# The last MLP chunk's weights kept raw for two readers, in a prompt and sample decoder step

## The chip, the cores and the metric

One core of a Trainium2 chip runs the whole step as one launch. The metric is the device time of one execution in microseconds; three executions were timed, and one more was recorded by the profiler.

## The reference, cut to what matters

A one-layer decoder handles a prompt (512 tokens, width 1024) and a sample (8 sequences of 4 tokens against a paged cache). Both go through the same weights:

```python
def layer_out(x, attn, pool, mods, w_out, norm_mlp, w_up, w_down):
    _, _, g1, sh2, sc2, g2 = mods
    x = x + g1 * (jnp.concatenate([attn, pool], axis=-1) @ w_out)
    h = rms_norm(x, norm_mlp) * (1 + sc2) + sh2
    return x + g2 * (jnp.square(jax.nn.relu(h @ w_up)) @ w_down)
```

`w_up` is 1024 x 4096 and `w_down` 4096 x 1024, all in float32. A final RMSNorm gives the outputs. The sample's attention reads its cache page by page, 32 pages of keys and values for each of the 8 sequences.

## The kernel before, in words

The hidden width of 4096 is cut into 8 chunks of 512 (`N_CH`). For the prompt, a chunk is four "up" products (`up`, L1939) and eight "down" products (`down`, L1958). Each product is done in three passes with operands split into a high and a low part: ScalarE copies a raw weight quarter (128 partitions x 1024, 512 KB) into its high part (`up_high` L875, `down_high` L981), GpSimd subtracts to get the low part (`weights_low` L715), and PE multiplies (`three_pass` L1688, recorded at L1587). Both parts of a quarter live in W's slots 2 and 3; the raw quarter is loaded into the place where its low part will be, so a load has to wait until PE has used the quarter before it.

The prompt's chunks 0 to 7 run one after the other, and PE interleaves them with the attention of sequence i + 1 (`weigh_values`, L1980) and the key scores of i + 2. Values come through a ring of four slots in W's slot 1, keys through one in the lower half of rw; SP issues the loads in a fixed order (`section`, L549), waiting for PE or VectorE where a buffer must come free.

After the last sequence the sample's own 32 tokens are pushed through w_out and all 8 chunks of the MLP with unsplit weights ("the tail"). The pieces are 2 MB each and are loaded by `load_tail(n)` (L577): n = 0, 1 are the two halves of w_out, n = 2 + 2i and 3 + 2i the up and down weights of the sample's i-th chunk. Six buffers hold them: 0 is mixT, 1 is W's slot 0, 2 the lower half of rw, 3 W's slot 1, 4 hT, 5 the upper half of rw. hT and the upper half of rw carry the prompt's activations until the last up product of the last chunk is done. `TAIL_AT` says which buffer a piece takes. SP's program (L587 to L627) issues the pieces in order, each behind a wait for the use that frees its buffer, with the prompt's last quarters in between. As SP works strictly in order, a wait holds back everything after it.

PE's program for the end stands at L2169 to L2209: the prompt's last chunk (`LAST` = 7) is interleaved with `sample_out`, `sample_up(i)` and `sample_down(i)`. Between an up and a down product of the sample stand a fold on PE (`fold_up`, L2133, transposes at L2136), a relu on ScalarE (`sample_relu`, L1042, at L1047) and a square on VectorE. ScalarE's order for the end is written out at L1050 to L1067:

```python
            hidden(LAST, 3)
            sample_relu(1)
            down_high(LAST, 2)
            sample_relu(2)
            down_high(LAST, 3)
            for i in range(3, N_CH):
                sample_relu(i)
```

GpSimd's order for it is `back(LAST - 1)` and `front(LAST)` (L735 to L754): the last two steps are the low parts of the down quarters 2 and 3. At the end `final_rows` and `final_norm` write the prompt's rows, SP stores them behind piece 17 (L628), and the sample's result follows its last down product.

Of the kernel before, what the change touches and what calls it, by code (L numbers as in the profile page):

```python
# [17 lines left out]
ALU = mybir.AluOpType  # L18
ACT = mybir.ActivationFunctionType
AX = mybir.AxisListType  # L20

P = 128
D = 1024
FT = D // P
S = 512
TT = S // P
DB, DT = 8, 4
# [3 lines left out]
HP = AW // P  # L31
# [7 lines left out]
BLOCKS = 16  # L39
# [8 lines left out]
PIECE = 512  # L48
SLOTS = 4
# [80 lines left out]
def decoder_step(nc, x_prompt, x_sample, cache_k, cache_v, state_pool, page_table, c_prompt, c_sample, w_ada, b_ada,  # L130
# [4 lines left out]
    with ctx:  # L135
# [21 lines left out]
        h_lo, g_hi, g_lo, rw_split, W_split, first_hi = shared("_split", F32R, ctx)  # L157
# [136 lines left out]
        w_landed = [sem(f"w_landed{i}") for i in range(4)]  # L294
        quarter_landed = [sem(f"quarter_landed{i}") for i in range(4)]
        tail_landed = [sem(f"tail_landed{i}") for i in range(6)]
# [3 lines left out]
        v_used = sem("v_used")  # L300
# [29 lines left out]
        up_ps, relu_ev, sqr_ev, dn_ps, dn_ev = sems("up_ps relu_ev sqr_ev dn_ps dn_ev")  # L330
        h2_norm, h2_raw, h2_high, g_high, g_low = sems("h2_norm h2_raw h2_high g_high g_low")
        w_high, w_low = sems("w_high w_low")
# [4 lines left out]
        sup_ps, srelu, ssqr, sdn_ps, xs_done = sems("sup_ps srelu ssqr sdn_ps xs_done")  # L337
# [9 lines left out]
        wup_d = w_up.rearrange("l (k p) n -> (l p) k n", p=P)  # L347
        wdown_d = w_down.rearrange("l (c k p) n -> (l c) p k n", p=P, k=PIECE // P)
# [13 lines left out]
        PRE_SLOT = [0, 1, 2, 0, 1, 0, 2, 0, 3, 2, 1, 0, 1, 0, 1, 0]  # L362
# [4 lines left out]
        RAW, HIGH = 2, 3  # L367
        PARTS = 4
        N_CH = FF // PIECE
# [17 lines left out]
        LAST = DB - 1  # L387
# [3 lines left out]
        def block_landed(b, j):  # L391
# [5 lines left out]
        tail_slots = [mixT[:, :, :].rearrange("p a b -> p (a b)"), W[:, 0, :], rw[:, 0:4096], W[:, 1, :],  # L397
                      hT[:, :, :].rearrange("p a b -> p (a b)"), rw[:, 4096:8192]]

        TAIL_AT = (0, 1, 2, 3, 0, 1, 2, 3, 4, 5, 0, 1, 2, 3, 4, 5, 0, 1)  # L400

        N_TAIL = 2 + 2 * N_CH

        def tail_lands(n):

            return tail_landed[TAIL_AT[n]], 16 * TAIL_AT[:n + 1].count(TAIL_AT[n])


        def tail_slot(n, cols=PIECE):
# [6 lines left out]
        def up_quarter(b, q):  # L416
            return OUT_QUARTERS + 2 * PARTS * b + q

        def down_quarter(b, q):
            return OUT_QUARTERS + 2 * PARTS * b + PARTS + q  # L420
# [6 lines left out]

        def rows_part(slot, q, memory=W):
            return memory[:, slot, 1024 * q:1024 * q + 1024]

        def split_slot(s, cols=PIECE):
            return W_split[:, s, :].rearrange("p (k n) -> p k n", n=cols)
# [18 lines left out]
        def _(sp):  # L451
# [62 lines left out]
            def load_values(b, j, first=False):  # L514

                load_block(cv, v_ring, v_landed, b, j, None if first else (v_used, BLOCKS * b + j - SLOTS + 1))

            def load_up(b, q):

                sp.dma_start(up_part(q), wup_d[:, :, bass.ds(b * PIECE + q * P, P)]).then_inc(quarter_landed[q], 16)  # L520

            def load_down(b, q):

                sp.dma_start(down_part(q), wdown_d[bass.ds(b, 1), :, :, 2 * q * P:2 * (q + 1) * P]
                             .rearrange("a p k n -> (a p) k n")).then_inc(quarter_landed[q], 16)
# [9 lines left out]
            for m in range(FT):  # L535
                for n in range(4 * m, 4 * m + 4):
                    b, j = (SLOTS + n) // BLOCKS, (SLOTS + n) % BLOCKS
# [37 lines left out]
            sp.dma_start(nfb, bass.AP(norm_final.tensor, 0, [[0, P], [1, D]])).then_inc(nf_in, 16)  # L575

            def load_tail(n):  # L577
                i = n // 2 - 1
                if n < 2:
                    src, dst = wout_d[:, :, n * PIECE:(n + 1) * PIECE], tail_slot(n)  # L580
                elif n % 2 == 0:
                    src, dst = wup_d[:, :, i * PIECE:(i + 1) * PIECE], tail_slot(n)
                else:
                    src, dst = wdown_d[i, :, :, :], tail_slot(n, D)
                sp.dma_start(dst, src).then_inc(tail_landed[TAIL_AT[n]], 16)

            load_tail(0)  # L587
            for u in range(UNITS):
                section(LAST - 2, u, keys=u < 2)
                if u == 5:  # L590
                    sp.wait_ge(kt_ev, PAGES * DB)
                    load_tail(2)
                    sp.wait_ge(qk, UNITS * DB)
                    load_tail(1)
            sp.wait_ge(up_ps, HP * LAST)
            load_down(LAST - 1, 3)
            for j in range(2, 4):
                load_values(LAST, j)
            for q in range(PARTS):
                if q < PARTS - 1:  # L600
                    for j in range(4 * q + 4, 4 * q + 8):
                        load_values(LAST, j)
                sp.wait_ge(dn_ps, FT * (LAST - 1) + 2 * q + 2)
                load_up(LAST, q)
            sp.wait_ge(v_used, BLOCKS * DB)
            load_tail(3)
            sp.wait_ge(so_ps, 1)
            load_tail(4)
            sp.wait_ge(up_ps, HP * LAST + 1)
            load_down(LAST, 0)  # L610
            load_tail(5)
            sp.wait_ge(up_ps, HP * LAST + 2)
            load_down(LAST, 1)
            sp.wait_ge(sup_ps, 1)
            load_tail(6)
            sp.wait_ge(up_ps, HP * LAST + 3)
            load_down(LAST, 2)
            sp.wait_ge(sdn_ps, 1)
            load_tail(7)
            sp.wait_ge(up_ps, HP * LAST + 4)  # L620
            load_down(LAST, 3)
            load_tail(8)
            load_tail(9)
            for n in range(10, N_TAIL):
                before = n - 1 - TAIL_AT[n - 1::-1].index(TAIL_AT[n])
                sp.wait_ge((sup_ps, sdn_ps)[n % 2], before // 2)
                load_tail(n)  # L627
            for t in range(TT):  # L628
                sp.wait_ge(fin_y, t + 1)
# [12 lines left out]
        def _(pool):  # L642
# [27 lines left out]
            for g, w in enumerate(WINDOWS):  # L670
                src, sh, n = uT[:, g, :], 1, 0
                while sh < w:
                    lo = 2 * sh - 1
                    chain(pool.tensor_tensor(win[n % 2][:, lo:UP], src[:, lo:UP], src[:, lo - sh:UP - sh], ALU.add))
                    src, sh, n = win[n % 2], 2 * sh, n + 1
# [6 lines left out]
            for g, w in enumerate(WINDOWS):  # L682
                src, sh, n = uS[:, g, :, :], 1, 0
                while sh < w:
# [3 lines left out]
                    src, sh, n = winS[:, n % 2, :, :], 2 * sh, n + 1  # L688
# [23 lines left out]
                                   qmask[:, :, :, None].to_broadcast([P, CUTS, 2 * QUADS, DT]), ALU.mult)\  # L712
                    .then_inc(q_cur, 1)

            def weights_low(done, q):  # L715

                pool.wait_ge(w_high, done)
                pool.tensor_tensor(rows_part(RAW, q, W_split), rows_part(RAW, q), rows_part(HIGH, q, W_split),  # L718
                                   ALU.subtract).then_inc(w_low, 1)

# [1 line left out]
                weights_low(m + 1, m % PARTS)  # L722

            def up_low(b, q):
                weights_low(up_quarter(b, q) + 1, q)

            def down_low(b, q):
                weights_low(down_quarter(b, q) + 1, q)

            def hidden_low(b, m):  # L730

# [58 lines left out]
        def _(act):  # L790
# [83 lines left out]

            def up_high(b, q):  # L875

                act.wait_ge(quarter_landed[q], 16 * (up_quarter(b, 0) // PARTS + 1))
                act.activation(rows_part(HIGH, q, W_split), rows_part(RAW, q), ACT.Copy).then_inc(w_high, 1)  # L878

# [100 lines left out]

            def down_high(b, q):  # L981

                act.wait_ge(quarter_landed[q], 16 * (down_quarter(b, 0) // PARTS + 1))
                act.activation(rows_part(HIGH, q, W_split), rows_part(RAW, q), ACT.Copy).then_inc(w_high, 1)  # L984

# [599 lines left out]
        def _(pe):  # L1585
# [465 lines left out]
            for m in range(FT):  # L2051
                project_out(m, 0, 4)
                if m:
                    n = 2 * m - 2
# [9 lines left out]
                if m:  # L2064
                    n = 2 * m - 1
# [26 lines left out]
                weigh_values(LAST, u)  # L2092

            def piece_landed(n):
                pe.wait_ge(*tail_lands(n))

            def sample_out():
# [144 lines left out]
```

## Time and profile before

| | |
|---|---|
| median of three executions | 884.61 us (883.03 to 887.43) |
| the profiled execution | 884.93 us |
| its span, first to last instruction | 883.1 us |
| PE busy, share of the span | 836.8 us, 95% |
| DMA | 254.03 MB, mean 288 GB/s |
| TensorE's mean granted clock | 0.98 of 2.4 GHz |

The profile is one execution. Times in its views are microseconds from the span's start. PE is TensorE's matmuls, PEld its weight loads, DVE VectorE, ACT ScalarE, POOL GpSimd, and SPq the sequencer of SyncE, which issues the DMAs. A line number such as L1587 is that of the kernel; where a helper records every matmul, all have its line. An arrow in brackets says what ended the idle time before an instruction.

### The profile page before, as it was taken

Reading aid. Unit: us, or ns where it says so; the run is one execution under the profiler, and the core shown is the slowest. Engines: PE = TensorE matmul, PEld = TensorE weight load, DVE = VectorE, ACT = ScalarE, POOL = GpSimd, SP = SyncE. Lnnn points to the kernel's source line nnn. Section 1 sums busy time; section 2 is a strip of 40 time slices with the busy share of each in tenths; the row PEclk is TensorE's granted clock in tenths of the full one; section 3 lists DMA queues with packets and bytes.
Section 4 is the critical chain, followed back from the end, with each engine's and each line's share of the span. In section 5 each row is a group of like instructions: output and inputs, shape, how many; then the busy total and the mean of one; then the engine's idle time right before and its main releaser. Section 6 shows DMA issues by size and latency. Waiting matters only on the chain.

```text
span 883.1 us, 20264 instructions
## 1 busy us (share of the span) xinstructions
PE 836.8 (95%) x7664; PEld 590.1 (67%) x7664; DVE 444.8 (50%) x850; ACT 336.5 (38%) x701; POOL 292.9 (33%) x191
## 2 busy tenths in 40 slices
PE   5899999998998799999999999999999999999985
PEld 3677777665776366666666666667667666578874
DVE  2743222764778784664674574575565450221222
ACT  4232222887012664337127127127127127123111
POOL 0330002957132263344244244244244244323200
PEclk9799999999999899999999999999999999999998
DMA  8942226698998679999999999999899989988997
GB/s 298 335 158 96 96 74 256 197 339 258 310 305 250 221 224 313 333 346 339 319 322 309 315 320 313 303 324 316 294 340 330 343 251 365 304 315 300 396 398 281
DMA packets 168097, 254.03 MB, mean 288 GB/s; under 512 B 10502, under 2 KB 69723, under 8 KB 168027
## 3 DMA queue, kind: packets, MB, share of 16 engines
q1 hardware_dynamic: 167267, 250.66, 83.4%
q0 software_dynamic: 768, 2.51, 0.7%
q8 instruction: 43, 0.70, 0.3%
q14 instruction: 19, 0.16, 0.1%
HBM read 248.56 MB, written 4.75 MB: 287 GB/s over the span
## 4 chain that ended last, share of the span: by engine, by line
PE 83%; DVE 6%; DMA 3%; ACT 3%; issue 2%; POOL 1%; SPq 1%; DVEq 0%; ACTq 0%
PE PS L1587 80%; POOL hT_split L656 1%; DMA W<-in_cache_v_dram 1%; DMA mixT<-in_x_prompt_dram 1%; PE PS L1936 1%; DMA W<-in_w_up_dram 1%; PE PS L1810 1%; DVE W L1356 1%; DVE mixT L1296 1%; DVE hT L1135 1%; ACT mixT L905 1%; DVE xT L1424 1%; PE PS L2166 1%; DVE mixT L1293 0%; DVE stat L1298 0%
## 5 line engine op out<-in xcount | busy, mean ns | idle before, releaser
L718 POOL TENSOR_TENSOR W_split<-W,W_split 128x1024 fp32r<-128x1024 f32 x72 | 172.4, 2394 | 311.7 <-ACT W_split L878 141.9
L1587 PE MATMUL PS<-gT_split,W_split 128*128 128x512 f32 x576 | 200.0, 407 | 1.0 <-DVE xT L1424 0.2
L1356 DVE STREAM_TRANSPOSE W<-rwT 128x512 f32<-128x512 f32 x256 | 163.4, 683 | 59.4 <-DMA rwT<-in_cache_k_dram 36.5
L1587 PE MATMUL PS<-rwT_split,W_split 128*128 128x512 f32 x512 | 178.0, 409 | 5.8 <-POOL hT_split L656 5.8
L1587 PE MATMUL PS<-hT_split,W_split 128*128 128x512 f32 x416 | 162.5, 400 | 0.5 <-ACT mixT L951 0.5
L1587 PEld LDWEIGHTS PS<-gT_split,W_split 128*128 128x128 f32 x576 | 108.5, 188 | 54.2 <-issue 18.0
L1587 PEld LDWEIGHTS PS<-rwT_split,W_split 128*128 128x128 f32 x512 | 97.4, 190 | 40.6 <-issue 16.6
L878 ACT ACTIVATE W_split<-W 128x1024 fp32r<-128x1024 f32 x32 | 33.9, 1059 | 178.8 <-DMA W<-in_w_up_dram 178.8
L1587 PE MATMUL PS<-kT_split,W_split 128*128 128x512 f32 x256 | 100.1, 391 | 0.6 <-issue 0.6
L1424 DVE SCALAR_TENSOR_TENSOR xT<-PS,mods,xT 128x512 f32<-128x512 f32 x64 | 47.2, 738 | 101.8 <-PE PS L1587 101.6
L1587 PEld LDWEIGHTS PS<-hT_split,W_split 128*128 128x128 f32 x416 | 79.5, 191 | 16.3 <-issue 1.6
L1587 PE MATMUL PS<-mixT_split,W_split 128*128 128x512 f32 x224 | 80.2, 401 | 1.0 <-POOL hT_split L656 1.0
L1587 PE MATMUL PS<-W,smp 128*32 128x512 f32 x512 | 71.4, 604 | 1.1 <-issue 0.8
L895 ACT ACTIVATE smp<-PS 32x128 f32<-32x128 f32 x256 | 68.4, 267 | 7.0 <-PE PS L1936 4.2
L1587 PEld LDWEIGHTS PS<-W,qcur 128*32 128x32 f32 x2048 | 52.6, 109 | 25.0 <-issue 21.0
L1587 PE MATMUL PS<-W,qcur 128*32 128x128 f32 x2048 | 69.0, 275 | 0.1
L733 POOL TENSOR_TENSOR kT_split<-kT,gT_split 128x512 fp32r<-128x512 f32 x32 | 42.6, 1332 | 65.1 <-ACT gT_split L979 65.0
L1587 PEld LDWEIGHTS PS<-kT_split,W_split 128*128 128x128 f32 x256 | 48.2, 188 | 7.7
L1587 PEld LDWEIGHTS PS<-mixT_split,W_split 128*128 128x128 f32 x224 | 42.7, 191 | 13.4 <-issue 5.0
L984 ACT ACTIVATE W_split<-W 128x1024 fp32r<-128x1024 f32 x32 | 33.8, 1056 | 44.6 <-DMA W<-in_w_down_dram 44.3
L975 ACT ACTIVATE kT<-PS 128x512 f32<-128x512 f32 x32 | 19.1, 596 | 64.8 <-PE PS L1587 64.7
L1587 PEld LDWEIGHTS PS<-W,smp 128*32 128x32 f32 x512 | 11.0, 108 | 27.4 <-issue 23.9
(286 smaller groups left out, 956.8 us busy)
## 6 DMA issues: line engine op xcount, KB each, us to landing
W<-in_cache_v_dram SPq DMA_DIRECT2D x256, 256.0 KB, 4.0
rwT<-in_cache_k_dram SPq DMA_DIRECT2D x256, 256.0 KB, 4.2
W<-in_w_ada_dram SPq DMA_DIRECT2D x12, 2048.0 KB, 10.7
W<-in_w_up_dram SPq DMA_DIRECT2D x32, 512.0 KB, 5.7
W<-in_w_down_dram SPq DMA_DIRECT2D x32, 512.0 KB, 5.8
W<-in_w_down_dram SPq DMA_DIRECT2D x6, 2048.0 KB, 15.5
W<-in_w_in_dram SPq DMA_DIRECT2D x3, 2048.0 KB, 7.9
rwT<-in_w_up_dram SPq DMA_DIRECT2D x3, 2048.0 KB, 10.2
```

The costliest lines, as they stand in the source:

```text
L656: pool.tensor_tensor(h_lo[:, f, :], hT[:, f, :], high[:, f, :], ALU.subtract).then_inc(ready, 1)
L718: pool.tensor_tensor(rows_part(RAW, q, W_split), rows_part(RAW, q), rows_part(HIGH, q, W_split), ALU.subtract).then_inc(w_low, 1)
L733: pool.tensor_tensor(g_lo[:, m, :], kT[:, m, :], g_hi[:, m, :], ALU.subtract).then_inc(g_low, 1)
L878: act.activation(rows_part(HIGH, q, W_split), rows_part(RAW, q), ACT.Copy).then_inc(w_high, 1)
L895: last = act.activation(dst, src, ACT.Copy)
L905: act.activation(logits[s][:, 0:n], logits[s][:, 0:n], ACT.Exp, bias=stat[:, 0, s:s + 1], scale=-1.0, accum_out=stat[:, 1, s:s + 1]).then_ ...
L975: act.activation(kT[:, m, :], bank(5 + m % 2), ACT.Relu).then_inc(relu_ev, 1)
L984: act.activation(rows_part(HIGH, q, W_split), rows_part(RAW, q), ACT.Copy).then_inc(w_high, 1)
L1135: dve.tensor_tensor(hT[:, f, :], xT[:, f, :], bank(7), ALU.mult).then_inc(h_norm, 1)
L1356: dve.transpose(ktb[u % 2][:, :, g, :], k_ring[:, j % SLOTS, pg, :]).then_inc(kt_ev, 1)
L1424: dve.scalar_tensor_tensor(xT[:, m, :], bank(5 + m % 2), mods[:, G2 + m, 0:1], xT[:, m, :], ALU.mult, ALU.add).then_inc(dn_ev, 1)
L1587: return pe.matmul(out, lhsT, rhs, start=start, stop=stop, **kw)
```

## The change

The prompt's last chunk and the sample need the same 4 MB of weights. Before, they are loaded twice: as eight quarters for the prompt and as two pieces for the sample's chunk 7. After, the sample starts with chunk 7, pieces 2 and 3 hold it as raw quarters, and ScalarE and GpSimd read these for the prompt's split too. The eight loads of the prompt go; pieces 2 and 3 come as four quarters each; the raw pieces stay until GpSimd has subtracted the last quarter from them. The order of the buffers changes with it: pieces 7, 8 and 9 take buffers 4, 5 and 3 instead of 3, 4 and 5, and so on for 13 to 15, and the waits on SP follow.

```diff
--- before.py
+++ after.py
@@ -397,13 +397,16 @@
         tail_slots = [mixT[:, :, :].rearrange("p a b -> p (a b)"), W[:, 0, :], rw[:, 0:4096], W[:, 1, :],
                       hT[:, :, :].rearrange("p a b -> p (a b)"), rw[:, 4096:8192]]
 
-        TAIL_AT = (0, 1, 2, 3, 0, 1, 2, 3, 4, 5, 0, 1, 2, 3, 4, 5, 0, 1)
+        TAIL_AT = (0, 1, 2, 3, 0, 1, 2, 4, 5, 3, 0, 1, 2, 4, 5, 3, 0, 1)
 
         N_TAIL = 2 + 2 * N_CH
+        SHARED_UP, SHARED_DOWN = 2, 3
+        SAMPLE_CHUNKS = (N_CH - 1,) + tuple(range(N_CH - 1))
 
         def tail_lands(n):
 
-            return tail_landed[TAIL_AT[n]], 16 * TAIL_AT[:n + 1].count(TAIL_AT[n])
+            pieces = [m for m in range(n + 1) if m not in (SHARED_UP, SHARED_DOWN) and TAIL_AT[m] == TAIL_AT[n]]
+            return tail_landed[TAIL_AT[n]], 16 * len(pieces)
 
 
         def tail_slot(n, cols=PIECE):
@@ -427,6 +430,20 @@
 
         def rows_part(slot, q, memory=W):
             return memory[:, slot, 1024 * q:1024 * q + 1024]
+
+        def last_up(q):
+            return tail_slots[TAIL_AT[SHARED_UP]].rearrange("p (k n) -> p k n", k=FT)[:, :, q * P:(q + 1) * P]
+
+        def last_down(q):
+            return tail_slots[TAIL_AT[SHARED_DOWN]].rearrange("p (k n) -> p k n", k=HP)[:, :, 2 * q * P:2 * (q + 1) * P]
+
+        def last_up_landed(q):
+
+            return w_landed[q], 16 * (PRE_SLOT.count(q) + 1)
+
+        def last_down_landed(q):
+
+            return quarter_landed[q], 16 * (down_quarter(LAST, 0) // PARTS)
 
         def split_slot(s, cols=PIECE):
             return W_split[:, s, :].rearrange("p (k n) -> p k n", n=cols)
@@ -575,7 +592,7 @@
             sp.dma_start(nfb, bass.AP(norm_final.tensor, 0, [[0, P], [1, D]])).then_inc(nf_in, 16)
 
             def load_tail(n):
-                i = n // 2 - 1
+                i = SAMPLE_CHUNKS[n // 2 - 1]
                 if n < 2:
                     src, dst = wout_d[:, :, n * PIECE:(n + 1) * PIECE], tail_slot(n)
                 elif n % 2 == 0:
@@ -584,46 +601,46 @@
                     src, dst = wdown_d[i, :, :, :], tail_slot(n, D)
                 sp.dma_start(dst, src).then_inc(tail_landed[TAIL_AT[n]], 16)
 
+            def load_last_up(q):
+                sp.dma_start(last_up(q), wup_d[:, :, LAST * PIECE + q * P:LAST * PIECE + (q + 1) * P])\
+                  .then_inc(w_landed[q], 16)
+
+            def load_last_down(q):
+                sp.dma_start(last_down(q), wdown_d[LAST, :, :, 2 * q * P:2 * (q + 1) * P]).then_inc(quarter_landed[q], 16)
+
             load_tail(0)
             for u in range(UNITS):
                 section(LAST - 2, u, keys=u < 2)
                 if u == 5:
                     sp.wait_ge(kt_ev, PAGES * DB)
-                    load_tail(2)
+                    for q in range(PARTS):
+                        load_last_up(q)
                     sp.wait_ge(qk, UNITS * DB)
                     load_tail(1)
             sp.wait_ge(up_ps, HP * LAST)
             load_down(LAST - 1, 3)
             for j in range(2, 4):
                 load_values(LAST, j)
+            for j in range(SLOTS, BLOCKS):
+                load_values(LAST, j)
+            sp.wait_ge(v_used, BLOCKS * DB)
             for q in range(PARTS):
-                if q < PARTS - 1:
-                    for j in range(4 * q + 4, 4 * q + 8):
-                        load_values(LAST, j)
-                sp.wait_ge(dn_ps, FT * (LAST - 1) + 2 * q + 2)
-                load_up(LAST, q)
-            sp.wait_ge(v_used, BLOCKS * DB)
-            load_tail(3)
+                load_last_down(q)
             sp.wait_ge(so_ps, 1)
             load_tail(4)
-            sp.wait_ge(up_ps, HP * LAST + 1)
-            load_down(LAST, 0)
             load_tail(5)
-            sp.wait_ge(up_ps, HP * LAST + 2)
-            load_down(LAST, 1)
             sp.wait_ge(sup_ps, 1)
+            sp.wait_ge(w_low, up_quarter(LAST, PARTS - 1) + 1)
             load_tail(6)
-            sp.wait_ge(up_ps, HP * LAST + 3)
-            load_down(LAST, 2)
+            sp.wait_ge(up_ps, HP * DB)
+            load_tail(7)
+            load_tail(8)
             sp.wait_ge(sdn_ps, 1)
-            load_tail(7)
-            sp.wait_ge(up_ps, HP * LAST + 4)
-            load_down(LAST, 3)
-            load_tail(8)
+            sp.wait_ge(w_low, down_quarter(LAST, PARTS - 1) + 1)
             load_tail(9)
             for n in range(10, N_TAIL):
                 before = n - 1 - TAIL_AT[n - 1::-1].index(TAIL_AT[n])
-                sp.wait_ge((sup_ps, sdn_ps)[n % 2], before // 2)
+                sp.wait_ge((sup_ps, sdn_ps)[before % 2], before // 2)
                 load_tail(n)
             for t in range(TT):
                 sp.wait_ge(fin_y, t + 1)
@@ -712,9 +729,15 @@
                                    qmask[:, :, :, None].to_broadcast([P, CUTS, 2 * QUADS, DT]), ALU.mult)\
                     .then_inc(q_cur, 1)
 
-            def weights_low(done, q):
+            def weights_low(done, q, raw=None):
 
                 pool.wait_ge(w_high, done)
+                if raw is not None:
+                    n = raw.shape[-1]
+                    pool.tensor_tensor(rows_part(RAW, q, W_split).rearrange("p (k n) -> p k n", n=n), raw,
+                                       rows_part(HIGH, q, W_split).rearrange("p (k n) -> p k n", n=n),
+                                       ALU.subtract).then_inc(w_low, 1)
+                    return
                 pool.tensor_tensor(rows_part(RAW, q, W_split), rows_part(RAW, q), rows_part(HIGH, q, W_split),
                                    ALU.subtract).then_inc(w_low, 1)
 
@@ -722,10 +745,10 @@
                 weights_low(m + 1, m % PARTS)
 
             def up_low(b, q):
-                weights_low(up_quarter(b, q) + 1, q)
+                weights_low(up_quarter(b, q) + 1, q, last_up(q) if isinstance(b, int) and b == LAST else None)
 
             def down_low(b, q):
-                weights_low(down_quarter(b, q) + 1, q)
+                weights_low(down_quarter(b, q) + 1, q, last_down(q) if isinstance(b, int) and b == LAST else None)
 
             def hidden_low(b, m):
 
@@ -874,6 +897,12 @@
 
             def up_high(b, q):
 
+                if isinstance(b, int) and b == LAST:
+                    act.wait_ge(*last_up_landed(q))
+                    act.wait_ge(dn_ps, FT * (LAST - 1) + 2 * q + 2)
+                    act.activation(rows_part(HIGH, q, W_split).rearrange("p (k n) -> p k n", n=P), last_up(q), ACT.Copy)\
+                       .then_inc(w_high, 1)
+                    return
                 act.wait_ge(quarter_landed[q], 16 * (up_quarter(b, 0) // PARTS + 1))
                 act.activation(rows_part(HIGH, q, W_split), rows_part(RAW, q), ACT.Copy).then_inc(w_high, 1)
 
@@ -980,6 +1009,12 @@
 
             def down_high(b, q):
 
+                if isinstance(b, int) and b == LAST:
+                    act.wait_ge(*last_down_landed(q))
+                    act.wait_ge(up_ps, HP * LAST + q + 1)
+                    act.activation(rows_part(HIGH, q, W_split).rearrange("p (k n) -> p k n", n=2 * P), last_down(q), ACT.Copy)\
+                       .then_inc(w_high, 1)
+                    return
                 act.wait_ge(quarter_landed[q], 16 * (down_quarter(b, 0) // PARTS + 1))
                 act.activation(rows_part(HIGH, q, W_split), rows_part(RAW, q), ACT.Copy).then_inc(w_high, 1)
 
@@ -2092,6 +2127,10 @@
                 weigh_values(LAST, u)
 
             def piece_landed(n):
+                if n in (SHARED_UP, SHARED_DOWN):
+                    for q in range(PARTS):
+                        pe.wait_ge(*(last_up_landed(q) if n == SHARED_UP else last_down_landed(q)))
+                    return
                 pe.wait_ge(*tail_lands(n))
 
             def sample_out():
```

## Rows read from the trace of the kernel before

**Rows 1.** The page: its head, engine 1 of part 1, the DMA total of part 2.
```profile
span 883.1 us, 20264 instructions
...
PE 836.8 (95%) x7664; PEld 590.1 (67%) x7664; DVE 444.8 (50%) x850; ACT 336.5 (38%) x701; POOL 292.9 (33%) x191
...
DMA packets 168097, 254.03 MB, mean 288 GB/s; under 512 B 10502, under 2 KB 69723, under 8 KB 168027
```

**Rows 2.** The chain that ended last, 690 to 884 us: shares; start us, us, what.
```profile
by line: PE PS L1587 79.8%; DMA W<-in_cache_v_dram 5.4%; issue 2.9%; PE PS L2166 2.3%; SPq L507 1.8%; DVE xTs L1530 1.3%; PE PS L2136 0.9%; DVE smp L1547 0.5%; ACT W L1076 0.3%; DVE smp L1581 0.2%; SPq L502 0.2%; DVE gS L1528 0.2%; DVE smp 
...
860.82 2.51 issue
```

**Rows 3.** SP's timeline, start us and us: an up quarter, pieces 8, 9, 17, last store.
```profile
753.99 0.42 SPq L520 DMA_DIRECT2D W<-in_w_up_dram  x1
...
812.97 0.65 SPq L585 DMA_DIRECT2D hT<-in_w_up_dram  x1
813.66 1.75 SPq L585 DMA_DIRECT2D rwT<-in_w_down_dram  x1
...
852.53 4.96 SPq L585 DMA_DIRECT2D W<-in_w_down_dram  x1
...
878.65 2.64 SPq L633 DMA_DIRECT2D out_dram<-smp  x4
```

**Rows 4.** DMA issues, us to landing: value page (718.5), up quarter (775.5), pieces 7, 8, 17.
```profile
W<-in_cache_v_dram SPq DMA_DIRECT2D x2, 256.0 KB, 2.7
...
W<-in_w_up_dram SPq DMA_DIRECT2D x1, 512.0 KB, 4.1
...
W<-in_w_down_dram SPq DMA_DIRECT2D x1, 2048.0 KB, 7.8
...
hT<-in_w_up_dram SPq DMA_DIRECT2D x1, 2048.0 KB, 12.3
...
W<-in_w_down_dram SPq DMA_DIRECT2D x1, 2048.0 KB, 19.9
```

**Rows 5.** Busy time by window; the last three columns are PEclk, DMA share, GB/s.
```profile
796.00:802.00 6.00, 6.00 (x76) 4.67 (x75) 1.88 (x6) 2.59 (x4) 3.62 (x2) 0.72 0.58 212
812.50:872.00 59.50, 54.20 (x995) 45.81 (x998) 16.34 (x33) 10.83 (x23) 6.04 (x3) 0.97 1.04 398
862.00:868.00 6.00, 4.28 (x55) 3.79 (x56) 0.58 (x2) 0.54 (x2) 0.00 (x0) 0.72 1.05 395
```

**Rows 6.** PE's timeline: first use of pieces 6, 9, 10 and 17.
```profile
823.15 1.95 PE L1587 MATMUL PS<-rwT,hTs 128*32 128x128 f32 x64
...
840.30 1.96 PE L1587 MATMUL PS<-rwT,gS 128*32 128x128 f32 x64
842.07 1.93 PE L1587 MATMUL PS<-mixT,hTs 128*32 128x128 f32 x64
...
873.85 1.96 PE L1587 MATMUL PS<-W,gS 128*32 128x128 f32 x64 [0.79 <-DVE gS L1566]
```

**Rows 7.** ScalarE's and GpSimd's timelines around the last down quarter.
```profile
828.22 0.28 ACT L1047 ACTIVATE gS<-PS 128x128 f32<-128x128 f32 x1 [10.16 <-PE PS L2136]
828.39 1.05 ACT L984 ACTIVATE W_split<-W 128x1024 fp32r<-128x1024 f32 x1
...
829.52 2.38 POOL L718 TENSOR_TENSOR W_split<-W,W_split 128x1024 fp32r<-128x1024 f32 x1 [9.01 <-ACT W_split L984]
```

**Rows 8.** PE's timeline: value matmuls of the last two sequences.
```profile
740.49 1.05 PE L1587 MATMUL PS<-W,smp 128*32 128x512 f32 x4 [0.31 <-DMA W<-in_cache_v_dram]
...
749.58 1.81 PE L1587 MATMUL PS<-W,smp 128*32 128x512 f32 x8
...
754.95 1.06 PE L1587 MATMUL PS<-W,smp 128*32 128x512 f32 x8
...
766.79 1.63 PE L1587 MATMUL PS<-W,smp 128*32 128x512 f32 x8
...
771.29 1.43 PE L1587 MATMUL PS<-W,smp 128*32 128x512 f32 x8
```

## The prediction

> **What bounds the kernel now.** I read the page first, then the chain of work that ended last, then the last 150 us engine by engine. The page gives PE 95% of an 883.1 us span, while the queues move 254 MB at a mean of 288 GB/s [rows 1]. In the chain's last 193 us PE's split matmuls have 79.8%; "issue" (2.9%) is mostly pauses of PE, the longest 2.51 us [rows 2]. So the tail is PE's, and the question is by what margin over the transfers.
>
> That comes from two views. SP's timeline says when a tail piece is issued [rows 3], the DMA view how long it takes to land [rows 4]. Piece 8 is issued at 812.97 and lands 12.3 us later, at 825.3; piece 17, the last, at 852.53 and lands 19.9 later, at 872.4. The nine pieces 9 to 17 therefore land in 47.1 us, 5.23 us each, which is 401 GB/s for 2.1 MB; from 812.5 to 872 the engines moved 398 GB/s, DMA share 1.04 [rows 5]. PE starts on piece 17 at 873.85 [rows 6], 1.45 us after it landed. **From 812 on the tail's stream is one full queue whose end has 1.45 us of slack.** A hole cut into it beyond that moves the end. Before 812 the queue does have holes: 212 GB/s, share 0.58, from 796 to 802 [rows 5].
>
> **The change, part by part.** Durations are of the profiled execution: 884.93 us, span 883.1, so 1.83 lie outside the span. The median of three runs, 884.61, is 0.32 lower.
>
> *Removed:* the eight 512 KB quarters of the last chunk, 4.2 MB, 10.5 us of transfer at 401 GB/s. Where do they lie? The four up quarters are issued from 754 on, among values [rows 3]; each down quarter when PE ends an up product of the last chunk, the last of them just ahead of piece 8. So all but half a megabyte lies ahead of the full stretch, in room that nobody else needs. On the tail the removal is worth at most that one quarter, 1.3 us, and only if the stream behind it stays full.
>
> *Moved, and what decides:* piece 9. Before, its buffer was the upper half of rw, free when the last up product is done, and it was issued at 813.66, right behind piece 8 [rows 3]. After, it goes into W's slot 1, where the shared down chunk lies, and SP first waits until GpSimd has subtracted the last down quarter. When is that? ScalarE makes the high part of this quarter only after the relu of the sample's chunk 2, which waits for PE's fold: relu at 828.22, high part at 828.39, GpSimd's subtraction from 829.52 for 2.38, so 831.9 [rows 7]. The order on ScalarE, GpSimd and PE around this is not edited, and earlier data can't hasten it, since a fold on PE releases it, not a DMA. So piece 9 is issued at 831.95.
>
> Queued behind that wait on SP are all later pieces. Pieces 10 to 12 would have free buffers by 825.1 at the latest, when PE ends the sample's chunk 2 up [rows 6], but stand behind it. Pieces 7 and 8 go out when piece 8 does now and are done by about 825.5. The queue then stands empty until 832. That is the hole.
>
> *The sum on the tail:* a 2 MB piece with little ahead of it lands in 7.8 us (piece 7) [rows 4]. Piece 9: 831.95 + 7.8 = 839.8, just before PE wants it at 840.30 [rows 6]. Eight more at 5.23: piece 10 at 845.0 (wanted at 842.07, so PE waits 3 us), piece 16 at 876.4, piece 17 at 881.6. PE's chain from piece 10 to the last product, 873.85 - 842.07 = 31.8 us, would end at 876.8 if started at 845.0, so piece 17 sets the end: 881.6 - 873.85 = **+7.8 us**. What follows is as before. The prompt's stores, 2 MB, 5.2 us at the same pace, queue behind piece 17; the sample's store is issued 4.8 us after the last product's start [rows 3, 6], so they cost it 0.4 at most; I take none.
>
> The Trainium skill ("DMA: Bandwidth & Descriptors", section "Anatomy of one DMA") gives a DMA as a fixed 2.0 us plus bytes at 436 GB/s, fitted on another issuing path. By it, an estimate: 6.8 us for piece 9, 4.81 for each next, and an end 3.4 us later than now. The rows show 7.8 and 5.23 in this kernel, so the rows stand.
>
> *Shared up chunk:* it was one transfer of 2 MB; now it is four quarters with 512 B runs, three more issues on SP (0.4 us each, as the quarter in rows 3, hidden while SP waits for PE). It shares a full queue with values, and PE waits 0.31 us for a value page at 740.49 [rows 8]. Are short runs dearer? No row has 2 MB of them. A 256 KB page lands in 2.7 us and a 2 MB piece in 7.8, so 512 KB should take 3.4 on that line; an up quarter takes 4.1 [rows 4]. That is 0.7 per quarter, 2.8 for four, if none of it were latency; the other end is 0. I take 1.2, a little under the middle, because part is latency.
>
> *Values of the last sequence:* without up quarters between them, pages land earlier. Eight value matmuls take 1.06 us undisturbed; those at 766.79 and 771.29 took 1.63 and 1.43, with up quarters in the queue [rows 8]. That is 0.57 + 0.37 = 0.94 back. The 0.75 lost at 749.58 lies before the first up quarter and stays. Ends: 0 and 2.0 (all four waits). Net upstream +0.3, between -2.0 and +2.8; it shifts the fold, and so piece 9, one to one.
>
> *Costed at nothing:* the up high parts run earlier (they wait for PE's last use and no longer for a load behind it); PE's products start without a pause there, so nobody waited for them. Down high parts are released by the hidden chain as before, the raw data landing well ahead. Strided reads of the shared quarters by ScalarE and GpSimd: 1.05 and 2.38 us now [rows 7]; were they half as slow again, the last pair would hold piece 9 for 1.7 us more, else nothing. The sample's new chunk order changes no size.
>
> Sum: 884.93 + 7.8 + 0.3 = **893.0 us**.
>
> **The rivals.**
> *Faster.* If the subtraction of the last down quarter ended by 824, piece 9 would cost nothing. Then only the saving is left: value waits of 2.0 us, and PE's longest "issue" pause of 2.51 [rows 2], in the full stretch, if that is code arriving late through busy engines. 884.93 - 2.0 - 2.5 = 880.4. Against it: the order on ScalarE, and the fold that releases it [rows 7]. It decides only if that step moves by 8 us. Chance 0.05.
>
> *No change: the hole is made good.* After 832 the queue holds nothing but whole pieces. If they went at 435 GB/s, a tenth above the rows, a piece would take 4.82; 7.8 + 8 x 4.82 = 46.4 us, piece 17 at 878.4: +4.5, and +2.5 with the value waits gone, 887.4. Against it: 398 GB/s over 59.5 us [rows 5]. The skill's rule above would do the same, about 888 by its figures. Chance 0.13.
>
> *Slower still: PE at half clock.* With waits of 3 us TensorE can fall to 1.2 GHz: from 862 to 868, around its 2.51 us pause, the mean granted clock was 0.72 [rows 5]. Most of that would hide in PE's waits, but the last product, 64 matmuls in 1.96 us [rows 6], can't; at half clock it takes 2.0 more, and a longer wait at 740 could bring a slow stretch like that one, 0.28 of 6 us, 1.7: 893.0 + 3.7 = 896.7. Chance 0.20. The Trainium skill ("TensorE: Matmul & The Clock Gate", "The HAM clock gate") has the clock reduced by default and released by activity; the 0.72 beside the pause agrees.
>
> **How the numbers follow.** The forecast, a late piece 9 that costs 6 to 9 us, has 0.62; the three rivals 0.05, 0.13 and 0.20. The runs shown spread from 883.0 to 887.4; 0.5%, 4.4 us, is about what a measurement of this kernel can tell from no change, so slower begins at 889.4. Slower: 0.62 + 0.20 = 0.82; same 0.13; faster 0.05. The range: from 888.5 (upstream -2.0, and a queue most of the way to the second rival's) to 896.7.
>
> **What would show it.** Right: SP issues one piece near 832 after some 6 us in which DMA is nearly idle, then a burst; PE waits 2 to 3 us for mixT (piece 10) near 842 and for W (piece 17) near 880; the bytes fall by 4.2 MB; ScalarE's last high part still follows the relu at 828. Wrong: a last high part before 824, pieces landing well under 5.2 us apart, or PE never waiting for a tail piece.

## The result, and the profile after

The change makes the kernel slower: 895.14 us in the median of four runs (892.05 to 896.41), against 883.82 for the kernel before beside it; ratio 1.012, 95% interval 1.0075 to 1.0164. The profiled execution took 894.94 us, forecast 893.0. The page shows the traffic that the change saves, 4.2 MB [rows 1], with PE as busy as before and the span 10 us longer.

```profile
span 893.1 us, 20274 instructions
...
PE 836.0 (94%) x7664; PEld 589.4 (66%) x7664; DVE 443.3 (50%) x850; ACT 336.5 (38%) x701; POOL 292.3 (33%) x191
...
DMA packets 166530, 249.85 MB, mean 280 GB/s; under 512 B 10470, under 2 KB 69691, under 8 KB 166459
```

Where the 10 us are, SP's timeline tells. Pieces 7 and 8 go out at 813, then nothing for 19 us, then all the others; before, piece 7 went out at 809.65, and piece 9 followed piece 8 at once [rows 3].

```profile
813.00 0.37 SPq L602 DMA_DIRECT2D hT<-in_w_down_dram  x1
813.41 0.51 SPq L602 DMA_DIRECT2D rwT<-in_w_up_dram  x1
832.41 0.37 SPq L602 DMA_DIRECT2D W<-in_w_down_dram  x1
832.83 1.11 SPq L602 DMA_DIRECT2D mixT<-in_w_up_dram  x1
...
861.55 7.75 SPq L602 DMA_DIRECT2D W<-in_w_down_dram  x1
```

What SP waits for is the step that the prediction names, on ScalarE and GpSimd; these lines answer to [rows 7], each 0.4 us later:

```profile
828.65 0.28 ACT L1082 ACTIVATE gS<-PS 128x128 f32<-128x128 f32 x1 [10.16 <-PE PS L2175]
828.83 1.05 ACT L1015 ACTIVATE W_split<-W 128x1024 fp32r<-128x1024 f32 x1
...
829.96 2.38 POOL L737 TENSOR_TENSOR W_split<-W,W_split 128x1024 fp32r<-128x1024 f32 x1 [9.01 <-ACT W_split L1015]
```

829.96 + 2.38 = 832.34, and piece 9 is issued at 832.41. The windows show the hole, 8 GB/s with a DMA share of 0.03 where PE was still fully busy, and behind it a queue as full as before [rows 5]. PE is busy for 31.06 of 44 us there (the last three columns are PE's granted clock, DMA share, GB/s):

```profile
825.50:832.40 6.90, 6.90 (x69) 5.59 (x69) 2.60 (x7) 1.23 (x2) 2.38 (x1) 1.00 0.03 8
840.00:884.00 44.00, 31.06 (x582) 26.04 (x584) 10.10 (x19) 6.52 (x16) 0.00 (x0) 0.88 1.04 398
864.00:872.00 8.00, 3.93 (x80) 3.08 (x69) 1.66 (x4) 0.08 (x1) 0.00 (x0) 0.79 1.04 403
```

PE now waits for tail pieces, which it never did before. Its timeline:

```profile
846.70 2.68 PE L1622 MATMUL PS<-mixT,hTs 128*32 128x128 f32 x64 [4.00 <-DMA mixT<-in_w_up_dram]
...
868.34 3.55 PE L1622 MATMUL PS<-rwT,hTs 128*32 128x128 f32 x64 [3.95 <-DMA rwT<-in_w_up_dram]
...
878.88 3.40 PE L1622 MATMUL PS<-mixT,hTs 128*32 128x128 f32 x64 [2.62 <-DMA mixT<-in_w_up_dram]
...
883.86 1.95 PE L1622 MATMUL PS<-W,gS 128*32 128x128 f32 x64 [0.82 <-DMA W<-in_w_down_dram]
```

The last product starts at 883.86 and before at 873.85 [rows 6]: 10.0 us, the whole difference of the spans. The chain that ended last, PE's in [rows 2], now runs through two transfers from 839.62 on:

```profile
839.62 21.93 DMA hT<-in_w_down_dram
861.55 22.26 DMA W<-in_w_down_dram
883.86 2.00 PE PS L1622 x64
```

### The profile page after: what moved, and what is told of

It reads as the page before. It is cut to its first block, busy times and chain, and to the rows that moved or that the text cites. A ratio compares the mean times of both kernels' runs of the same rounds, so it can differ in the third digit from the quotient of the medians.

```text
span 893.1 us, 20274 instructions
## 1 busy us (share of the span) xinstructions
PE 836.0 (94%) x7664; PEld 589.4 (66%) x7664; DVE 443.3 (50%) x850; ACT 336.5 (38%) x701; POOL 292.3 (33%) x191
## 3 DMA queue, kind: packets, MB, share of 16 engines
q0 software_dynamic: 768, 2.51, 0.8%
## 4 chain that ended last, share of the span: by engine, by line
PE 74%; DMA 9%; DVE 7%; ACT 3%; SPq 3%; issue 2%; POOL 2%; DVEq 0%; ACTq 0%
PE PS L1622 72%; DMA W<-in_w_down_dram 2%; DMA hT<-in_w_down_dram 2%; DMA W<-in_cache_v_dram 2%; POOL hT_split L673 2%; DMA mixT<-in_x_prompt_dram 1%; SPq L524 1%; DVE W L1391 1%; SPq L605 1%; PE PS L1971 1%; DMA W<-in_w_up_dram 1%; PE PS L1845 1%; DVE mixT L1331 1%; DVE hT L1170 1%; ACT mixT L934 1%
## 5 line engine op out<-in xcount | busy, mean ns | idle before, releaser
L741 POOL TENSOR_TENSOR W_split<-W,W_split 128x1024 fp32r<-128x1024 f32 x64 | 153.0, 2391 | 285.4 <-ACT W_split L907 126.6
L907 ACT ACTIVATE W_split<-W 128x1024 fp32r<-128x1024 f32 x28 | 29.6, 1058 | 157.7 <-DMA W<-in_w_up_dram 157.6
L1019 ACT ACTIVATE W_split<-W 128x1024 fp32r<-128x1024 f32 x28 | 29.6, 1057 | 45.1 <-DMA W<-in_w_down_dram 45.0
```

## The experiments

My theory: piece 9's wait for GpSimd's last subtraction empties the queue, and that is the whole loss. Rivals: the shared reads or the upstream part of the change cost it; PE's clock does; or any wait at that place does, whether the queue runs empty or not. In the diffs "-" is the kernel named first.

**1. The order of the buffers.** The kernel after, with the buffers handed out in the order in which they become free: mixT, W's slot 0 and rw's lower half take pieces 9 to 11, and the late slot takes piece 12.

```diff
-        TAIL_AT = (0, 1, 2, 3, 0, 1, 2, 4, 5, 3, 0, 1, 2, 4, 5, 3, 0, 1)
+        TAIL_AT = (0, 1, 2, 3, 0, 1, 2, 4, 5, 0, 1, 2, 3, 4, 5, 0, 1, 2)
...
-            sp.wait_ge(sdn_ps, 1)
-            sp.wait_ge(w_low, down_quarter(LAST, PARTS - 1) + 1)
-            load_tail(9)
-            for n in range(10, N_TAIL):
+            for n in range(9, N_TAIL):
+                if n == 12:
+                    sp.wait_ge(w_low, down_quarter(LAST, PARTS - 1) + 1)
```

> The changed kernel with the buffers of the sample's pieces 9 to 17 handed out in the order in which they come free (9 to mixT, 10 to W slot 0, 11 to the lower rw, 12 to W slot 1, where the shared down chunk lies): the same loads, splits and sharing, but the late wait for GpSimd's last subtraction stands before piece 12 instead of piece 9. Theory (the hole in the queue behind that wait is the whole loss): pieces 9 to 11 go out at 814 to 825, the queue is unbroken from 813, piece 7 lands at 821.7 as in the changed kernel and piece 17 ten pieces of 5.23 us later, at 874.0, where the kernel before had PE start on it at 873.85: 885 us, within 2 us of the kernel before. Rival (short runs, strided splits or the sample's new chunk order cost it): still 893 to 896.

Measured: 885.16 us, ratio to before 1.0018 (0.9995 to 1.0041). The whole loss is gone with everything else of the change in place. In the trace (an execution of 889.65 us) piece 9 goes out at 818.46, and PE's waits from 812 on name no tail piece (total us, times, longest us):

```profile
PE PS L1621 <- issue: 5.5, 3, 2.5
PE PS L1621 <- ACT W L1110: 1.5, 1, 1.5
PE PS L2174 <- DVE smp L1581: 1.2, 3, 0.4
PE PS L1621 <- DVE gS L1600: 0.8, 1, 0.8
```

**2. The wait alone, in the kernel before.** One line between pieces 8 and 9; nothing is shared.

```diff
             load_tail(8)
+            sp.wait_ge(w_low, down_quarter(LAST, PARTS - 1) + 1)
             load_tail(9)
```

> The kernel before with one line more: SP waits for GpSimd's last low part ahead of piece 9. Nothing is shared, no quarter is moved, every load is kept. Theory: piece 9 is issued at 832 behind an idle queue, lands at 840 and piece 17 eight pieces later, at 881.6 to 884: +8 to +10 us, 893 to 895, like the changed kernel. Rival (the sharing itself costs, not the wait): 884 to 886.

Measured: 893.68 us, ratio 1.0115 (1.0076 to 1.0155), so this line alone costs 9.6 us of 884.07, nearly the change's 11.3. It empties the queue and makes PE wait for the same kind of pieces (SP's timeline, the window before it, PE's waits):

```profile
830.02 0.37 SPq L585 DMA_DIRECT2D rwT<-in_w_down_dram  x1
```

```profile
824.00:830.00 6.00, 6.00 (x63) 4.82 (x65) 1.82 (x4) 1.23 (x2) 2.38 (x1) 1.00 0.00 0
```

```profile
PE PS L1588 <- DMA mixT<-in_w_up_dram: 6.3, 2, 3.5
PE PS L1588 <- DMA hT<-in_w_up_dram: 3.5, 1, 3.5
```

**3. A shorter wait at the same place.** As 2, but for GpSimd's subtraction of the third quarter instead of the fourth.

```diff
-            sp.wait_ge(w_low, down_quarter(LAST, PARTS - 1) + 1)
+            sp.wait_ge(w_low, down_quarter(LAST, PARTS - 2) + 1)
```

> As the run with the wait in the kernel before, but for GpSimd's last low part but one, which ends at 820.5. Theory: piece 8 lands at 825.3 and a piece needs some 2.6 us before its bytes flow (7.8 alone less 5.23), so an issue up to 822.7 finds the queue still busy and costs nothing: 884 to 885.5 although piece 9 goes out 6.8 us late. Rival (what counts is how late SP is, not whether the queue runs empty): +5 to +7, 890 to 892.

Measured: 883.41 us, ratio 1.0006 (0.9975 to 1.0037). SP stands still for over 7 us, and it costs nothing: what was already issued keeps the queue full in this very stretch and after it (SP's timeline, the windows). Piece 8 lands at 823.6 (811.22 + 12.4) and piece 9 at 828.7 (818.79 + 9.9), one piece's time later.

```profile
811.22 0.52 SPq L585 DMA_DIRECT2D hT<-in_w_up_dram  x1
818.79 0.37 SPq L585 DMA_DIRECT2D rwT<-in_w_down_dram  x1
```

```profile
811.00:819.00 8.00, 8.00 (x155) 6.70 (x147) 0.58 (x2) 2.90 (x5) 3.67 (x2) 1.00 1.04 398
819.00:872.00 53.00, 46.61 (x854) 39.05 (x844) 16.37 (x33) 8.03 (x19) 2.38 (x1) 0.97 1.04 398
```

It is not the wait that costs, then, but the time for which the queue is empty.

**4. Only the up chunk shared.** Kernel before, with the up half of the change (quarters, readers, chunk order); the down quarters are loaded as before and `TAIL_AT` is the old one.

```diff
-                    load_tail(2)
+                    for q in range(PARTS):
+                        load_last_up(q)
...
-                sp.wait_ge(dn_ps, FT * (LAST - 1) + 2 * q + 2)
-                load_up(LAST, q)
```

> Only the up chunk shared; the down quarters loaded as in the kernel before, with its buffers and its waits. Theory: nothing waits for the last down subtraction, so the tail is that of the kernel before; the up quarters gone from among the values give back up to 0.9 us and the four short-run loads of piece 2 take 1 to 2 us at the wait for values near 740: 884 to 887. Rival (the up half of the sharing carries the loss): 890 or more.

Measured: 884.01 us, ratio 1.0007 (0.9977 to 1.0037). The upstream half is no measurable part of the loss; half of the saved bytes bring nothing measurable either.

**5. Piece 9 out of turn.** Kernel after; SP issues pieces 10 and 11 first, then waits for piece 9's buffer.

```diff
-            sp.wait_ge(sdn_ps, 1)
-            sp.wait_ge(w_low, down_quarter(LAST, PARTS - 1) + 1)
-            load_tail(9)
-            for n in range(10, N_TAIL):
+            for n in (10, 11, 9) + tuple(range(12, N_TAIL)):
+                if n == 9:
+                    sp.wait_ge(w_low, down_quarter(LAST, PARTS - 1) + 1)
```

> The changed kernel, buffers and waits as they are, but SP issues pieces 10 and 11 ahead of 9, so that only 9 stands behind GpSimd's last subtraction together with 12 to 17. Piece 9 itself is as late as in the changed kernel. Theory (pieces queued behind the wait make the loss, since the queue empties): 10 and 11 go out at about 815 and 821 and keep the queue busy until 837; piece 9 lands at about 843, 2 us after PE wants it, and piece 17 at 874 to 875: 885 to 887. Rival (the lateness of piece 9 itself is the loss): 893 to 896.

Measured: 887.57 us, ratio 1.0035 (1.0004 to 1.0066). Most of the loss goes. PE waits 2.32 us for piece 9 and 2.36 for piece 17, whose product then runs at the lower clock level (granted clock 0.50 from 874.7 to 878.4), 3.64 us against 1.96 [rows 6]. It starts 0.88 us later than in the kernel before; with the 1.68 that it takes longer, this is the 2.6 us between the spans (885.7 and 883.1). The expectation had left the clock out:

```profile
843.39 3.48 PE L1621 MATMUL PS<-W,gS 128*32 128x128 f32 x64 [2.32 <-DMA W<-in_w_down_dram]
...
874.73 3.64 PE L1621 MATMUL PS<-W,gS 128*32 128x128 f32 x64 [2.36 <-DMA W<-in_w_down_dram]
```

**6. The up quarters spread out.** Kernel of 1, with the four up quarters among the values of the last sequence, one after every four pages, and not in one bunch ahead of them. The second half of w_out (`load_tail(1)`) moves behind them.

```diff
...
+                if j % 2 == 0 and j < 12:
+                    load_last_up(j // 2 - 2)
                 load_values(LAST, j)
+                if j == 11:
+                    load_tail(1)
```

> The run with rotated buffers, with the shared up quarters and the second half of w_out issued not in one burst near 722 but one by one among the last sequence's values, where the removed up quarters stood. Theory: the value waits near 741 and 750 (2.4 and 0.2 us in the rotated run, 0.3 and 0.75 in the kernel before) go, and with no hole in the queue the kernel is 2 to 3 us faster than the rotated one: 881.5 to 883.5, ratio to the kernel before 0.997 to 1.000. Rival (PE is then held by tail pieces or by the quarters coming late for the splits): no gain, 885 or more.

Measured: 888.41 us, ratio 1.0038 (1.0014 to 1.0061), a miss. The waits near 741 are gone, but the values at 752 to 762 take 1.55 to 1.69 us instead of 1.06, and PE waits 2.77 us for one of the last pages. The slower values are those whose pages stand behind a quarter. The longest wait is for pages issued from 763 on, right behind the half of w_out, which had moved too; so this run does not price the quarters alone. PE's timeline, and SP's line between:

```profile
752.51 1.69 PE L1621 MATMUL PS<-W,smp 128*32 128x512 f32 x8
...
761.21 0.43 SPq L602 DMA_DIRECT2D W<-in_w_out_dram  x1
...
774.14 3.27 PE L1621 MATMUL PS<-W,smp 128*32 128x512 f32 x8 [2.77 <-DMA W<-in_cache_v_dram]
```

**7. An almost empty queue.** Kernel of 1, with an eighth (up) or a quarter (down) of pieces 10 to 17 loaded.

```diff
+                if n >= 10:
+                    src, dst = src[:, 0:1, :], dst[:, 0:1, :]
                 sp.dma_start(dst, src).then_inc(tail_landed[TAIL_AT[n]], 16)
```

> The run with rotated buffers, with only one slice of each of the sample's pieces 10 to 17 loaded (the rest of the buffer holds older data, so the sample's result leaves out most of those weights); waits, matmuls and their order are unchanged. It asks what PE's three issue pauses near 848, 858 and 866 are, 0.6, 1.4 and 2.5 us long in every kernel whose queue is full there. If they are code that comes late through busy DMA engines, they shrink to under 1 us in sum when the engines are idle, and the span falls by 3 to 4.5 us against the rotated run's profile. If they belong to PE's program itself, they stay at 4.5.

Measured: one run of 876.93 us, too few for a ratio; the trace has the finding. In the kernel before PE pauses with nothing but "issue" to wait for; here no such pause is listed, and the clock is 1.00 from 836 to 866. First PE's waits of the kernel before from 812 on, then those here, then the window:

```profile
PE PS L1587 <- issue: 4.5, 3, 2.5
```

```profile
PE PS L1623 <- ACT W L1112: 1.5, 1, 1.5
PE PS L2176 <- DVE smp L1583: 1.2, 3, 0.4
PE PS L1623 <- DVE gS L1602: 0.8, 1, 0.8
```

```profile
836.00:866.00 30.00, 27.97 (x593) 24.35 (x594) 11.05 (x21) 6.80 (x17) 0.00 (x0) 1.00 0.31 111
```

From the fold of the sample's chunk 2 to the last product's start it takes 39.3 us (826.53 to 865.85), against 45.95 in the kernel before (827.90 to 873.85): 6.6 us of the tail before are the pauses, 4.5, and for the most part the lower clock behind them (a mean of 0.95 over 36 us from 838 on is 1.8). In the kernel of 1, from which this one is made, the stretch takes 46.7 us (831.89 to 878.57), with pauses of 5.5. The span fell by 12.7 us against the profile of 1, where 3 to 4.5 were expected: 7.4 of it lie in this stretch, and 5.4 ahead of it, where the two kernels do the same, so they are a difference between two executions.

**8. The up chunk as one transfer.** Kernel after, with piece 2 loaded as one transfer in whole 2 KB rows.

```diff
-                    for q in range(PARTS):
-                        load_last_up(q)
+                    sp.dma_start(tail_slot(SHARED_UP), wup_d[:, :, LAST * PIECE:(LAST + 1) * PIECE]).then_inc(w_landed[0], 16)
```

> The changed kernel with piece 2 fetched as one 2 MB load again, its rows 2 KB long, and ScalarE and PE waiting for it as a whole. It measures the price of the four loads with 512 B runs: the wait for value pages near 741 was 0.3 to 0.9 us in the three profiles with one load and 1.9 to 2.4 in the three with four. If the runs are the reason, it is 0.3 to 0.9 again, and the end of the tail is as in the changed kernel, 892 to 895, since the hole is there. If not, the wait stays near 2.

Measured: one run of 895.63 us, in the range of the kernel after, since the hole is still there. PE's waits for values from 735 to 800, here and then in the kernel after:

```profile
PE PS L1621 <- DMA W<-in_cache_v_dram: 0.6, 2, 0.3
```

```profile
PE PS L1622 <- DMA W<-in_cache_v_dram: 1.9, 2, 1.6
```

In the same view from 735 to 765 the five kernels with quarters there (after, 1, 4, 5, 7) have 1.9 to 3.1 us, 2.3 in the mean, and the seven with one transfer (before, 2, 3, 8 to 11) 0.3 to 0.9, 0.6 in the mean. So the four quarters cost PE some 1.8 us more than one transfer, where I took 1.2. SP needs 6.49 us to issue them, against 0.50 here (SP's timelines, after and here):

```profile
722.42 6.49 SPq L605 DMA_DIRECT2D rwT<-in_w_up_dram  x4
```

```profile
723.12 0.50 SPq L616 DMA_DIRECT2D rwT<-in_w_up_dram  x1
```

From 724 to 732 the engines move 307 GB/s in the kernel after, at a DMA share of 1.09, and 371 here. Whether the 512 B runs do it or the four transfers in place of one is not parted, since this edit undoes both.

**9. Both repairs together.** Kernel of 1 with the edit of 8: buffers in the order of their freeing, piece 2 as one transfer.

> The run with rotated buffers and, besides, piece 2 fetched as one 2 MB load: both costs found so far, the hole and the short runs, taken away with the sharing kept. Theory: 2 us under the rotated run, so 882.5 to 884 where that had 885.2, ratio to the kernel before 0.997 to 1.000: the 4 MB less to load are worth next to nothing, because the three pauses of PE and the full queue from 813 on still set the end. Rival (the saved loads do pay once nothing else is in their way): 880 or less.

Measured: 883.15 us, ratio 0.9999 (0.998 to 1.0017). With both costs removed the 4.2 MB saved are worth nothing measurable (the interval leaves room for 0.2% either way).

**10. The last up product whole.** Kernel of 9; PE ends the prompt's last up product before the sample's first down product, so that hT and the upper half of rw become free sooner.

```diff
             up(LAST, 3, 0, 4)
-            sample_down(0)
             up(LAST, 3, 4, FT)
 
+            sample_down(0)
             sample_up(1)
```

> The run before this one, with PE doing the sample's first down product after the prompt's last up product and not in its middle, so that hT and the upper rw come free and pieces 7 and 8 go out 2 us earlier. If the transfers still set the end, piece 17 lands 2 us earlier and so does the end: 880.5 to 882. If PE's own chain with its three pauses sets it, nothing changes: 882.5 to 884.

Measured: 881.73 us, ratio 0.9977 (0.996 to 0.9995): the fastest version, 0.2% below the kernel before, with an interval that ends just below 1. In the trace of 9 the last product waits 1.23 us for piece 17; here it waits for no transfer:

```profile
874.33 1.95 PE L1620 MATMUL PS<-rwT,gS 128*32 128x128 f32 x64 [0.79 <-DVE gS L1599]
```

**11. The same order in the kernel before.** The edit of 10 and nothing else.

> The kernel before with PE's order of the run with early up products: the sample's first down product after the prompt's last up product. It asks whether that run's gain is the order's alone. Without the sharing, piece 7 sits in W slot 1 and waits for the very product that moves back, so it goes out some 3 us later while piece 8 goes out 2 us earlier; piece 17 is not earlier than in the kernel before: 883 to 885.5, ratio 0.999 to 1.002. If the order alone is worth it: 0.998 or less, as the run with sharing (0.9977).

Measured: 886.34 us, ratio 1.0046 (1.0015 to 1.0077), slower by 0.5%. Pieces 16 and 17 come late now, and the last product, behind a wait of 2.37 us, runs at the lower clock level (granted clock 0.58 from 873.0 to 876.4), 3.29 us. So the gain of 10 isn't this order's alone. The trace shows where the time goes: piece 7 has to wait for the product that moved back and goes out at 810.05, a prompt's quarter and piece 8 stand behind it on SP, and the queue runs nearly empty again, 45 GB/s from 808 to 812, where the kernel before moves 278. In 10 the shared chunk sits in that buffer and piece 7 goes to hT, so no such wait arises. No run tests this hole by itself. PE's waits, then the window:

```profile
PE PS L1587 <- DMA W<-in_w_down_dram: 2.4, 1, 2.4
...
PE PS L1587 <- DMA mixT<-in_w_up_dram: 1.5, 1, 1.5
```

```profile
808.00:812.00 4.00, 4.00 (x130) 3.73 (x130) 0.20 (x1) 1.86 (x3) 1.76 (x2) 1.00 0.25 45
```

## Why the prediction was right

**The removal** (4.2 MB in room that nobody needs, worth nothing on the tail): right, shown by experiments 4 and 9, where it brings nothing that these runs can tell once its costs are gone.

**The moved piece** (issued at 831.95 behind the last subtraction): right to 0.46 us, and shown to be the cause from both sides: taking the wait from its place removes the loss (1), putting it alone into the kernel before makes the loss (2). Piece 8 lands at 827.3 (813.41 + 13.9) where I had 825.5, but from 825.5 on the engines move only 8 GB/s, so the hole is as long as I had it. Experiment 3 shows the step between, that an emptied queue is the price and not a waiting SP.

**The sum on the tail** (+7.8 us) was 2.3 us too small, most of it in one place, the restart of the stream. Landings are issue plus time to landing: piece 9 at 832.41 + 8.0 = 840.4, piece 17 at 861.55 + 22.3 = 883.85. That is 43.45 us for eight pieces, 5.43 each, where I took 5.23 from the stream before, which is 1.6 us too little. Piece 10 alone took 6.2 us behind piece 9, the later seven 5.3 each: I had priced a stream that starts from an empty queue by one in full flow. Experiment 2 bears out the sum, though not its split: from the issue of its first piece behind the hole to the landing of the last are 859.08 + 22.0 - 830.02 = 51.1 us, here 51.4, and by my terms 7.8 + 8 x 5.23 = 49.6; but there the first piece takes 9.0 us and the next eight 5.26 each. So the restart costs 1.5 to 1.8 us that I left out, and no run shows why. With 0.46 for the later issue and 0.2 for the first landing (8.0, not 7.8) it adds up: 7.8 + 1.6 + 0.46 + 0.2 = 10.06, measured 10.0. The Trainium skill ("DMA: Bandwidth & Descriptors", "Anatomy of one DMA"), whose figures gave an end 3.4 us later as an estimate, lies further off: rows decide, 8.0 and 5.43 against its 6.8 and 4.81.

**What PE does meanwhile**: I had it start piece 10 at 845.0 and then run ahead of the transfers, to wait 2 to 3 us for piece 17. It started it at 846.70, waited again, for pieces 14 and 16 above all, and reached piece 17 only 0.82 us before it landed. Had piece 17 landed 0.82 us sooner behind piece 16, PE's own work on piece 16 would have set the end. (The 79.8% of the chain that I gave to the split matmuls belong to all matmuls that the helper records at L1587, the sample's too; the sum does not rest on it.)

**Upstream** (+0.3): +0.43 at the relu, but by other terms. The four quarters cost 1.61 + 0.32 - 0.31 = 1.6 near 741, and their issues on SP took 6.49 us, not 0.4 each; the product at 752.17 is 0.36 longer than its like in [rows 8]; the two matmuls at 766 and 771 gave back their 0.94, as forecast. Net +1.0. Beside it PE was 0.9 us late already at the value product of 684.14 (here 685.04), ahead of the first changed load, and 1.6 us came back between the sample's products at 784.27 and 800.37 (before: 782.24 and 799.92), since the slow stretch at 796 to 802, clock 0.72 [rows 5], has 1.00 in this run. That 1.0 + 0.9 - 1.6 comes out near the forecast is chance.

**At no cost**: the strided reads take 1.05 and 2.38 us, to the digit as before.

**The rivals.** *No change* fell: behind the hole the queue moves 398 GB/s, as before it, and makes nothing good. *Half clock* came, but not where I put it: the clock is 0.79 from 864 to 872, and the products behind the waits of 3.95 and 2.62 us take 3.55 and 3.40 instead of 1.95 (granted clock 0.53 and 0.56), hidden by the next transfer; the last product, behind a wait of 0.82, kept the higher level (1.00). In experiment 5, behind 2.36, it lost it (0.50). The Trainium skill ("TensorE: Matmul & The Clock Gate", "The HAM clock gate"), by which activity releases the clock, agrees with all three. *Faster* fell on its condition, the subtraction by 824. Its guess of what pauses PE is borne out in part: with the queue nearly empty the pauses are gone (7), but that it is code was not measured.

## What to carry to other kernels

Bytes saved where the queue had room were worth nothing measurable here; what the saving did to the order of the other transfers cost 1.2%. Whoever keeps a buffer for a second, later reader moves its next load: look up when that reader ends and what stands behind the load on the same in-order queue, and hand out buffers in the order in which they become free. A wait on the issuing engine cost only what it emptied the queue by, and the restart: 7 us of standing still cost nothing (3), 18 us cost 9.6 (2). So reckon from the landing of what is already issued.

## What I had not expected

The pauses of PE in the full stretch (0.61, 1.38 and 2.51 us in the kernel before) go when most of the transfers go. The DMA view of 838 to 874 lists a queue of its own for instructions, 5 packets beside 5161, as shares of the time of the same 16 engines:

```profile
q1 hardware_dynamic: 5161, 14.28, 102.7%
q8 instruction: 5, 0.08, 0.9%
```

In experiment 7, from 836 to 866, the instructions are the same 0.08 MB, the data far less, and no pause is listed:

```profile
q1 hardware_dynamic: 963, 3.24, 29.8%
q8 instruction: 5, 0.08, 1.2%
```

That it is PE's own code that comes late is read from this and was not measured by itself. In the kernel after none is listed either, with the queue full; there PE waits for pieces, which may hide them. Nor had I expected 2 MB in four transfers of 512 B runs to cost PE 1.8 us more than in one of 2 KB runs, in a queue that they share with pages wanted at once.
